# Keys of six heads turned by VectorE and exchanged through memory, in place of TensorE's transposes

### Which function is being tuned?

```python
xm_c = jax.nn.silu(xm_c).reshape(B, S, H_ML, DH_IN)
q = jnp.einsum('bshc,hck->bshk', xm_c, wq) * (DK ** -0.5)
k = jnp.einsum('bshc,hck->bshk', xm_c, wk)
v = jnp.einsum('bshc,hcv->bshv', xv, wv)
...
s = jnp.einsum('bthk,bshk->btsh', qc, kc) * w_intra
...
C_new = decay[..., None, None] * C + jnp.einsum('bsh,bshv,bshk->bhvk', wk, vc, kc)
n_new = decay[..., None] * n + jnp.einsum('bsh,bshk->bhk', wk, kc)
```

### What does the change do?

For heads 1 to 6 TensorE's eight transposes are left out. VectorE transposes 32x32 blocks of the keys from PSUM into `k_turned` (the memory of the convolution's first buffer), and GpSimd's queue stores that in device memory and loads it back in four parts, each into one quadrant of 32 partitions, so that the blocks themselves are exchanged too. VectorE then weights the keys from `k_moved` (the second buffer) in SBUF and not from PSUM. ScalarE copies only the own 256 columns of the keys, and waits for the store before it writes the first buffer again. Heads 0 and 7 stay as they were.

```diff
--- before.py
+++ after.py
@@ -177,6 +177,9 @@
 HEAD_SLOTS = 3
 HEAD_RING0 = RING.index(AT["xm", 3])
 XW = VW + VW % 2
+QUAD = 32
+QUADS = P // QUAD
+MOVES = 1 + QUADS
 
 
 def slot_of(i):
@@ -206,6 +209,7 @@
 G_ROWS = 32 + HEADS
 Y_PARTS = ((0, 2), (2, 4), (4, 6), (6, KB))
 C_STEPS = 17
+TURNED = range(1, HEADS - 1)
 
 
 def build(nc, x_t, small_d, limits_d, w_d, c0_d, rows_d, y_d, conv_d, hlast_d, c_d, m_d):
@@ -317,12 +321,15 @@
         with ExitStack() as st2:
             kp_lo = sb_in(st2, "kp_lo", [P, STATE_KC, DK], F32R)
         with ExitStack() as st2:
-            kp = sb_in(st2, "kp", [P, STATE_KC, DK])
-        kf = sb_in(st, "kf", [P, COLS])
+            kf_all = sb_in(st2, "kf_all", [P, COLS])
+        kp = sb_in(st, "kp", [P, STATE_KC, DK])
+        kf = sb_in(st, "kf", [P, OWN_KC * P])
         xm_raw = sb_in(st, "xm_raw", [P, 2, COLS + TAIL])
         xc_hi = sb_in(st, "xc_hi", [P, 2, COLS], F32R)
         with ExitStack() as st2:
             conv = sb_in(st2, "conv", [P, 2, COLS])
+        with ExitStack() as st2:
+            k_quads = sb_in(st2, "k_quads", [P, 2, QUADS, KEYS, QUAD])
         xc_lo = sb_in(st, "xc_lo", [P, 2, COLS], F32R)
         xt = sb_in(st, "xt", [P, STATE_KC, XW], F32R)
         vo = sb_in(st, "vo", [P, OWN_KC, VW])
@@ -378,8 +385,8 @@
     rb_in, c0_in = [sem(f"rows_in{j}") for j in range(2)], [sem(f"state_in{j}") for j in range(2)]
     xmhi_ok, xmlo_ok, sig_ok, silu_ok, xchi_ok, xclo_ok = [sem("ml_" + n) for n in (
         "x_hi", "x_lo", "tanh", "silu", "c_hi", "c_lo")]
-    v_mm, k_mm, kt_mm, s_mm, state_mm, end_mm, num_mm = [sem("ml_" + n + "_mm") for n in (
-        "v", "k", "k_transposed", "scores", "state", "end", "num")]
+    v_mm, k_mm, s_mm, state_mm, end_mm, num_mm = [sem("ml_" + n + "_mm") for n in (
+        "v", "k", "scores", "state", "end", "num")]
     v_out, k_out, q_out, kt_out, nd_out = [sem("ml_" + n + "_out") for n in ("v", "k", "q", "kt", "num")]
     v_one = sem("ml_v_ones")
     xt_lo_ok = sem("ml_x_transposed_lo")
@@ -387,6 +394,7 @@
     g_out, gt_mm, gt_out, c_mm = [sem("ml_" + n) for n in ("g_out", "g_transposed", "g_transposed_out", "c_mm")]
     e_mask, e_ok, qw_ok, sw_ok, cst_ok, qn_ok, cend_ok = [sem("ml_" + n) for n in (
         "e_masked", "e", "q_weighted", "scores_weighted", "start_state", "q_n", "end_state")]
+    k_turn_ok, k_move_ok = sem("ml_k_quadrants_transposed"), sem("ml_k_quadrants_exchanged")
     c_st = sem("end_state_stored")
     rec_ok, z_out, z_ok, y_ok = [sem("ml_" + n) for n in ("reciprocal_then_h", "z_out", "z_tanh", "y")]
     xown_in = sem("x_own_in")
@@ -437,6 +445,9 @@
 
     first_tiles, other_tiles = slice(0, FIRST_TILES * P), slice(FIRST_TILES * P, CHUNK)
 
+    k_turned_d = nc.dram_tensor("k_turned_rows", (P, COLS), F32, kind="Internal").ap()
+    k_exchanged = k_turned_d.rearrange("(i k) (j w) -> j k i w", k=QUAD, j=QUADS)
+    k_turned, k_moved = k_quads[:, 0], k_quads[:, 1]
     block = outer.enter_context(nc.Block())
 
 
@@ -523,6 +534,15 @@
             pool.dma_start(rb[:, h % 2, :], rows_d[h:h + 1, :].broadcast_to([P, R_COLS])).then_inc(rb_in[h % 2], 16)
             pool.dma_start(c0[:, h % 2, :], c0_d[h]).then_inc(c0_in[h % 2], 16)
 
+        def exchange_keys(h):
+
+            pool.wait_ge(k_turn_ok, TURNED.index(h) + 1)
+            pool.dma_start(k_turned_d, k_turned.rearrange("p j c f -> p (j c f)")).then_inc(k_move_ok, 16)
+            pool.wait_ge(k_move_ok, 16 * MOVES * TURNED.index(h) + 16)
+            for j in range(QUADS):
+                quadrant = k_moved[j * QUAD:(j + 1) * QUAD].rearrange("p i c f -> p i (c f)")
+                pool.dma_start(quadrant, k_exchanged[j]).then_inc(k_move_ok, 16)
+
         pool.wait_ge(rows_st, 16)
         pool.wait_ge(used, used_by("pair", KB - 1))
         for h in range(2):
@@ -535,6 +555,8 @@
                 pool.dma_start(conv_d, ends[:]).then_inc(stored, 16)
                 pool.wait_ge(hout_ok, 2 * KB)
                 pool.dma_start(hlast_d, hend[:]).then_inc(stored, 16)
+            if h in TURNED:
+                exchange_keys(h)
             pool.wait_ge(cend_ok, h + 1)
             pool.dma_start(c_d[h], cend[:]).then_inc(c_st, 16)
             if h + 2 < HEADS:
@@ -785,13 +807,13 @@
                 branch_b(TAIL0)
 
             pe.wait_ge(k_out, 2 * h + 1)
-            for c in range(KEYS):
-                mm = nc.tensor.transpose(long_b[:, c * P:(c + 1) * P], kf[:, c * P:(c + 1) * P], small[:, S_ID:S_ID + P])
-            mm.then_inc(kt_mm, 1)
-
+            if h not in TURNED:
+                for c in range(KEYS):
+                    nc.tensor.transpose(long_b[:, c * P:(c + 1) * P], kf_all[:, c * P:(c + 1) * P], small[:, S_ID:S_ID + P])
             pe.wait_ge(q_out, h + 1)
+            kf_own = kf[:] if h in TURNED else kf_all[:, OWN_K0 * P:]
             for c in range(OWN_KC):
-                mm = nc.tensor.matmul(ps[:, 4, Q_COLS + c * OWN:Q_COLS + (1 + c) * OWN], kf[:, (OWN_K0 + c) * P:(OWN_K0 + c + 1) * P],
+                mm = nc.tensor.matmul(ps[:, 4, Q_COLS + c * OWN:Q_COLS + (1 + c) * OWN], kf_own[:, c * P:(c + 1) * P],
                                       qs[:], start=True, stop=True)
             mm.then_inc(s_mm, 1)
             if h + 1 < HEADS:
@@ -1021,6 +1043,8 @@
                 act.wait_ge(rows_tr, 1)
                 act.wait_ge(ix_ok, KB - 1)
                 act.wait_ge(used, used_by("pair", KB - 2))
+            if h - 1 in TURNED and b == 0:
+                act.wait_ge(k_move_ok, 16 * MOVES * TURNED.index(h - 1) + 16)
             tap0(KB + m, conv[:, b, :], xm_raw[:, b, :], ml(m, 0), ml(m, 4))
             a(xv_hi[:, b, :], xm_raw[:, b, TAIL + OWN_K0 * P:], ACT.Copy, xmhi_ok)
 
@@ -1128,7 +1152,10 @@
                 act.wait_ge(gelu_dve, 1)
                 a(fl(gl[:]), fl(gl[:]), ACT.Tanh, gelu_act, scale=GELU_C * GELU_K)
             act.wait_ge(k_mm, h + 1)
-            a(kf[:], long_b, ACT.Copy, k_out)
+            if h in TURNED:
+                a(kf[:], long_b[:, OWN_K0 * P:], ACT.Copy, k_out)
+            else:
+                a(kf_all[:], long_b, ACT.Copy, k_out)
             act.wait_ge(used, used_by("kqv", h))
             a(qs[:], ps[:, 4, Q_COLS - OWN:Q_COLS], ACT.Copy, q_out, scale=float(DK) ** -0.5)
             if h:
@@ -1561,6 +1588,10 @@
                     e_mask)
             dve.wait_ge(q_out, h + 1)
             tt(qw[:], qs[:], r[:, R_INTER:R_INTER + OWN], ALU.mult, qw_ok)
+            if h in TURNED:
+                dve.wait_ge(used, used_by("kqv", h))
+                V.transpose(k_turned.rearrange("p j c f -> p c j f"),
+                            long_b.rearrange("p (c j k) -> p c j k", c=KEYS, k=QUAD)).then_inc(k_turn_ok, 1)
             if 0 < h < HEADS - 1:
                 w_lo_part(("xm", 2 * h + 3))
             if h:
@@ -1568,14 +1599,22 @@
             if 0 < h < HEADS - 1:
                 long_out(KB + 2 * h + 2, ml(2 * h + 2, 5, TAIL))
 
-            dve.wait_ge(kt_mm, h + 1)
             if h == 0:
                 dve.wait_ge(gelu_dve, 3)
-            keys = long_b.rearrange("p (c k) -> p c k", k=DK)
-            weight = lambda first, n: ecol[:, first:first + n, h:h + 1].broadcast_to([P, n, DK])
+            if h in TURNED:
+                dve.wait_ge(k_move_ok, 16 * MOVES * (TURNED.index(h) + 1))
+                quads = lambda t: t.rearrange("p c (i f) -> p i c f", f=QUAD)
+                keys = lambda first, n: k_moved[:, :, first:first + n, :]
+                weight = lambda first, n: ecol[:, first:first + n, h:h + 1].rearrange(
+                    "p (a c) k -> p a c k", a=1).broadcast_to([P, QUADS, n, QUAD])
+            else:
+                quads = lambda t: t
+                all_keys = long_b.rearrange("p (c k) -> p c k", k=DK)
+                keys = lambda first, n: all_keys[:, first:first + n, :]
+                weight = lambda first, n: ecol[:, first:first + n, h:h + 1].broadcast_to([P, n, DK])
             dve.wait_ge(s_mm, h + 1)
-            tt(kp[:], keys[:, 0:STATE_KC, :], weight(E_PRE, STATE_KC), ALU.mult, kt_out)
-            tt(k_end[:], keys[:, OWN_K0:, :], weight(E_END, OWN_KC), ALU.mult, kt_out)
+            tt(quads(kp[:]), keys(0, STATE_KC), weight(E_PRE, STATE_KC), ALU.mult, kt_out)
+            tt(quads(k_end[:]), keys(OWN_K0, OWN_KC), weight(E_END, OWN_KC), ALU.mult, kt_out)
             dve.wait_ge(s_mm, h + 1)
             dve.wait_ge(e_ok, h + 1)
             tt(fl(s_w[:]), ps[:, 4, Q_COLS:Q_COLS + OWN_KC * OWN], fl(e_w[:]), ALU.mult, sw_ok)
```

### What does the profiler show before the change?

One profiled execution on the slowest core, in us unless ns is written; L12 is line 12 of the kernel. 1 busy time (PEld: TensorE's weight loads), 2 busy tenths in 40 slices (PEclk: granted clock), 3 DMA queues, 4 the chain that ended last, 5 costly groups with the idle time before them and its releaser, 6 DMA issues.

```text
span 704.6 us, 10548 instructions; the slowest of 8 cores (701.7 to 704.6 us)
## 1 busy us (share of the span) xinstructions
PE 688.2 (98%) x4302; PEld 625.8 (89%) x4302; DVE 436.1 (62%) x651; ACT 301.2 (43%) x409; POOL 28.8 (4%) x46
## 2 busy tenths in 40 slices
PE   8999999999999999999999999999999999999994
PEld 7888888888888988889889898888999999999993
DVE  4998999987879957658576595876842131110111
ACT  5837997777865533333334333443410211110011
POOL 2400000000100000000000000000100000000000
PEclk9999999999999999999999999999999999999997
DMA  8734444433241361612516233141659999999002
GB/s 252 247 107 120 127 127 127 128 101 115 52 120 31 89 139 40 158 52 90 132 46 157 51 92 86 34 126 50 169 183 287 336 328 333 339 322 343 13 1 34
DMA packets 31007, 100.14 MB, mean 142 GB/s; under 512 B 4008, under 2 KB 6080, under 8 KB 30960
## 3 DMA queue, kind: packets, MB, share of 16 engines
q1 hardware_dynamic: 28768, 94.51, 44.4%
q0 software_dynamic: 1648, 4.66, 3.4%
q10 hardware_dynamic: 544, 0.30, 0.3%
HBM read 97.75 MB, written 1.71 MB: 141 GB/s over the span
## 4 chain that ended last, share of the span: by engine, by line
PE 91%; DMA 3%; DVE 3%; issue 1%; ACT 1%; SPq 0%; DVEq 0%; ACTq 0%
PE ps L566 40%; PE ps L576 38%; PE ps L810 2%; DMA w_raw<-in_w 2%; PE ps L754 2%; PE ps L765 1%; DMA x_raw<-in_x_t 1%; PE ps L608 1%; PE ps L616 1%; PE ps L789 1%; PE ps L861 1%; PE ps L827 1%; PE ps L835 1%; PE ps L779 1%; DVE conv L1204 1%
## 5 line engine op out<-in xcount | busy, mean ns | idle before, releaser
L566 PE MATMUL ps<-u,w_hi 128*128 128x512 f32 x736 | 198.8, 392 | 0.2
L566 PEld LDWEIGHTS ps<-u,w_hi 128*128 128x128 f32 x736 | 136.7, 188 | 28.8 <-issue 1.3
L566 PE MATMUL ps<-u,w_lo 128*128 128x512 f32 x368 | 113.5, 390 | 0.0
L576 PE MATMUL ps<-u_own,w_raw 128*128 128x148 f32 x640 | 84.5, 289 | 0.0
L576 PEld LDWEIGHTS ps<-u_own,w_raw 128*128 128x128 f32 x640 | 82.5, 190 | 0.9
L566 PEld LDWEIGHTS ps<-u,w_lo 128*128 128x128 f32 x368 | 69.1, 188 | 14.6
L1204 DVE SCALAR_TENSOR_TENSOR conv<-xm_raw,small,conv 128x1024 f32<-128x1024 f32 x48 | 61.6, 1284 | 4.7 <-ACT conv L907 1.1
L907 ACT ACTIVATE conv<-xm_raw,small 128x1024 f32<-128x1024 f32 x16 | 19.9, 1245 | 74.6 <-DVE xm_raw L1207 74.6
L1207 DVE TENSOR_TENSOR xm_raw<-ps,rstd 128x1024 f32<-128x1024 f32 x16 | 19.6, 1224 | 42.1 <-PE ps L566 35.2
L1207 DVE TENSOR_TENSOR hid<-t_act,ps 128x148 f32<-128x148 f32 x32 | 9.9, 308 | 52.3 <-ACT t_act L907 52.3
L1207 DVE TENSOR_TENSOR w_lo<-w_raw,w_hi 128x1024 fp32r<-128x1024 f32 (+3 forms) x33 | 34.9, 1056 | 4.9 <-ACT w_hi L907 4.9
(11 more groups left out here) (260 smaller groups left out, 1244.1 us busy)
## 6 DMA issues: line engine op xcount, KB each, us to landing
w_raw<-in_w SPq DMA_DIRECT2D x91, 512.0 KB, 5.1
tail_p<-in_w SPq DMA_DIRECT2D x38, 512.0 KB, 18.7
tail_u<-in_w SPq DMA_DIRECT2D x16, 512.0 KB, 16.6
tail_s<-in_w SPq DMA_DIRECT2D x16, 512.0 KB, 16.1
x_raw<-in_x_t SPq DMA_DIRECT2D x8, 512.0 KB, 12.0
w_raw<-in_w SPq DMA_DIRECT2D x8, 256.0 KB, 4.3
w_v<-in_w SPq DMA_DIRECT2D x8, 256.0 KB, 4.5
rb<-out_rows POOLq DMA_DIRECT2D x8, 223.0 KB, 5.1
```

The costliest lines, as they stand in the source:

```text
L566: mm = nc.tensor.matmul(ps[:, bank + half, :], wp, xp[:, half * HALF:(half + 1) * HALF], start=(k == 0 and t == 0), stop=(k == len(pairs) ...
L576: mm = nc.tensor.matmul(out, w[:, k * P:(k + 1) * P], x(k), start=(first and k == 0), stop=(last and k == KB - 1))
```

### How fast was the old version?

| | |
|---|---|
| time, median of 3 runs | 705.33 us (704.69 to 705.76) |
| the profiled execution: its time / span of its slowest core | 706.51 / 704.6 us |
| TensorE busy | 688.2 us (98%) |
| VectorE / ScalarE / GpSimd busy | 436.1 / 301.2 / 28.8 us |
| share of TensorE in the chain that ended last | 91% |
| TensorE busy in the stretches 370:410, 410:450, 450:490 us | 39.28, 39.76, 39.76 of 40 us |
| VectorE busy in the same stretches | 26.70, 29.48, 29.47 of 40 us |
| VectorE's idle time before the first long block of a head is out (head 3) | 5.49 us |
| GpSimd's queue, one issue / landing of its 128.5 KB load from issue | 0.54 / 4.5 us |
| granted TensorE clock, 685:695 / 695:698 / 698:701 us (last product ends at 695.3) | 1.00 / 0.83 / 0.50 |

### What happened to the run time?

New time over old: 1.0211, so slower.

The changed kernel takes 720.44 us (median of 4, 719.05 to 720.89), the kernel before 705.23 us beside it: ratio 1.0211, 95% interval 1.0192 to 1.023, so 15.2 us slower. The forecast was 740 us (720 to 762): the direction is right and the measured time lies just inside the range, but the change was put at 34.8 us, more than twice what was measured.

The account below looks back on a forecast made before the run. The prediction took TensorE to bound the kernel where the change acts. From 705.3 us it added 29 for six heads' delay, net of the transposes gained, and 6 for running slow: 740 us, range 720 to 762.

Parts of the forecast that it names:

- VectorE stands about 6.3 us: At the weighting of the keys in each head: keys back near 407.7 us, where VectorE weights them at 401.44.
- Less 1.14 and 0.26 of slack: Behind the weighting: VectorE's idle and the start state's gap absorb that much of 6.3 us; net cost 4.9 a head.
- Every microsecond taken from TensorE's queue counts in full; six heads give 5.2 us: At the removed transposes: 0.87 us of TensorE a head, all gained, 5.2 us over six heads.
- the case told as the strongest on the other side: Store and loads land within 6 us, before 402; VectorE never stands; 700.1 us. Faster by over 0.2%: chance 0.04.
- 1 us a head for running slow: After each TensorE wait of over 5 us a head, a lowered clock adds 1 us a head, 6 us in all.

### Why was the prediction right in its direction and wrong in its size?

**The main cause, which was forecast.** The keys come back from memory after VectorE needs them, VectorE stands, and as it works in order, the next head's convolution, the copy of the sum that ScalarE makes behind it and the start state come late, and TensorE waits for the last two. With all of the exchange in place but VectorE not waiting for it (it weighted unturned keys), the kernel took 704.94 us; with the same exchange issued 4 us earlier, first on GpSimd's queue, 704.98 us; the kernel before took 705.07 us beside them, and the changed kernel 720.44. The wait is the whole loss, and it exists because GpSimd issues the store only after it has waited for the reciprocal of the previous head and issued two loads: at 405.98 us in a head in which the blocks were turned by 401.8 and the reciprocal let it go at 404.89.

**"VectorE stands about 6.3 us": mis-sized, and this is the step that failed.** The forecast added up the store's issue, its landing, the issue of the loads and the last landing, and had the keys back 6.3 us after VectorE could use them. In a typical head (head 4 of core 0) it weighted the keys 3.2 us later than it could have; its idle time before that is 3.03 us, in the median of all heads 3.24. Three terms were too long:
- the landing of the last load, 128 KB, was put at 4.9 us; it took 3.0 (this queue's transfers of 128.5 KB had taken 4.5 to 5.1 us before);
- the store's landing and GpSimd's waking were put at 5.8 us; they took 5.0;
- the new pass was to push GpSimd's queue back by 0.6 us. It pushed it by 0.1: from the start of the first long block to the issue of the rows it took 4.96 us before and 5.08 after. ScalarE copies 256 columns of the keys and not 1024 (0.39 us in place of 1.03), so the queries, and VectorE's work on them, came 0.3 us earlier, which is most of the difference. The diff showed that and the sum left it out.

Together 1.9 + 0.8 + 0.5 = 3.2 us, which is the difference between 6.3 and 3.2 within 0.1.

**"Less 1.14 and 0.26 of slack": right in its sum, in part by luck.** Of VectorE's wait the forecast took off 1.4 us, an idle time of VectorE's and the gap before the product that reads the start state. In the 39 of 48 heads that kept full clock the growth was the wait less 1.4 us in the median (1.21 to 1.50), for waits from 2.7 to 5.7 us. Step by step it went otherwise. In the typical head the weighting began 3.20 us late. 0.37 of that was taken up by a wait that the sum did not count: VectorE used to stand 0.29 us for ScalarE's copy of the weighted keys, and now finds it done. The idle time took 1.12, as forecast. At the start state the gap fell from 0.26 to 0.05 us, but 0.1 was lost again by the last product: growth 1.60. Counted from the delay the slack is thus 1.6 us; that it is 1.4 from the idle time comes from the 0.17 us by which that idle time is shorter than the delay. And the start state was not where TensorE stood first: it waited 1.0 us for ScalarE's copy of the sum, a wait that the forecast does not name, and the start state added the last 0.4 us.

**"Every microsecond taken from TensorE's queue counts in full; six heads give 5.2 us": wrong.** With the transposes left out and nothing put in their place the kernel took 705.11 us beside 705.07. TensorE waits 0.90 us in each head instead, for VectorE to empty the two PSUM banks that the next long block writes. The transposes filled that time. A stretch in which TensorE is busy 39 of 40 us still had work in it that was not on the path. In the sum the error hides, since the delay sets the end; in the case told as the strongest on the other side, 700.1 us with a fast exchange, it shows: the fast exchange was built and took 704.98 us.

**"1 us a head for running slow": the mechanism was right, the count was not.** The clock fell in 9 of 48 heads, each after a wait of VectorE of 4.1 us or more (one head with 5.66 us kept it), and cost 1.1 to 2.5 us there: on the slowest core 3.6 us in two heads, and none in the other four, where 6 us were forecast. With unused products in TensorE's wait the clock stayed at 1.00, and eight heads with waits of 4.3 to 4.8 us grew by the wait less 1.4 us and no more.

**The sum.** For the slowest core: six waits of together 23.6 us, less 6 times 1.4, is 15.2 us, where 29 were forecast; the clock 3.6, where 6 were; 0.2 us are not assigned; less 3 us that the forecast does not have, as the last output store lands in 3.5 us in place of 6.5: 16.0 us of span. The cores no longer store their outputs at the same moment, which would explain the faster landing, but no run tests it alone.

**What was not in the forecast: the cores drift apart.** In the first of the six heads VectorE waited 5.35 to 5.98 us on seven of eight cores, in the last one 2.7 to 3.4 us; the time is set by whichever core met most such waits (spans 712.0 to 719.1 us, where they had been 701.7 to 704.6). Why the store and loads take longer in that head was not settled; behind the two loads its store landed in 5.4 to 7.1 us, and with the exchange issued ahead of them in 3.7 to 4.4 us, on all cores.

### What carries over to other kernels?

Before work is taken off the busiest engine, look at what would release the instruction behind it: if another engine is at that moment still emptying the banks that it writes, the work removed was free. A round trip through memory is judged by its landing against the reader's time, and its start by all that stands ahead of it in the issuing queue; here moving it ahead of a wait for another engine and two loads was worth 15 us, and the same transfers then cost nothing. The slack between a late input and the end of the path can be read from the gaps of the trace before, and then prices any delay; every wait on the way has to be counted (0.29, 1.14 and 0.26 us here), also those for an engine that is itself early when the input is late.

### What did the runs show of the hardware that was not expected?

- VectorE's transpose of 32x32 blocks of 128x1024 f32 from PSUM took 1.24 us, as long as an ordinary pass of that size (1.22), although it writes in blocks of 32 columns; and weighting the keys from SBUF in such blocks took 0.96 us, as from PSUM.
- On GpSimd's queue each of the four loads of 128 KB landed 3.0 us after its issue (median), and a store of 512 KB in 3.9 us ahead of the two other loads and in 4.6 behind them (medians of heads 2 to 6); in the first of the heads in 4.0 and 6.3 us.
- The granted clock fell after TensorE had stood 2.04 us in one head and 3.36 in another, and stayed at 1.00 after 3.57 us in a third.
- A product of ones with ones in f32 took 0.23 us for 128 columns, as it is recorded as two.
